# Picking expert ids from 16-bit one-hot products and an addition tree, with three later stages moved earlier

**Profiler page.** The page is one execution under the profiler, slowest core; times in us unless marked ns, Lnnn a source line. Parts: engine busy times, 40 slices in busy tenths (PEclk is TensorE's granted clock), DMA queues, the critical chain, the costliest instruction groups (busy, mean ns, idle before and its releaser), DMA issues.

```text
span 3605.6 us, 60883 instructions
## 1 busy us (share of the span) xinstructions
PE 3477.3 (96%) x19206; PEld 3172.2 (88%) x19206; DVE 3057.3 (85%) x5845; ACT 1584.9 (44%) x2335; POOL 1391.9 (39%) x1140
## 2 busy tenths in 40 slices
PE   6999999999999999999999999999999999999999
PEld 5766777999999989999977677789999999999999
DVE  6899877999888778888868998779988897888888
ACT  3465434444555433333345644344455554333333
POOL 0000003576666644554500000035856664445442
PEclk9999999999999999999999999999999999999999
DMA  5111263467999999999921122624689999999998
GB/s 193 65 53 58 71 250 118 131 198 252 366 374 353 317 335 347 347 338 349 323 77 59 48 70 88 256 100 149 197 286 378 353 352 326 350 347 341 334 346 282
DMA packets 408599, 863.47 MB, mean 239 GB/s; under 512 B 165520, under 2 KB 231056, under 8 KB 407952
## 3 DMA queue, kind: packets, MB, share of 16 engines
q1 hardware_dynamic: 297456, 539.62, 44.3%
q0 software_dynamic: 73728, 268.47, 20.8%
q10 hardware_dynamic: 37152, 52.45, 3.9%
HBM read 774.41 MB, written 85.98 MB: 239 GB/s over the span
## 4 chain that ended last, share of the span: by engine, by line
issue 58%; POOL 24%; PE 15%; DMA 1%; POOLq 1%; DVE 0%; SPq 0%; ACT 0%; ACTq 0%; DVEq 0%
POOL gbuf L539 10%; POOL w_lo L523 7%; POOL spare L553 7%; PE ps L843 4%; PE ps L844 4%; PE ps L845 4%; DMA raw<-stream 1%; PE ps L589 1%; PE ps L590 1%; PE ps L591 1%; POOLq L552 0%; DMA gbuf<-u_rows,ids_u 0%; POOLq L551 0%; DVE w_lo L1791 0%; DMA gelu_scratch<-g_out 0%
## 5 line engine op out<-in xcount | busy, mean ns | idle before, releaser
L907 ACT CAST w_hi<-raw 128x1024 fp32r<-128x1024 f32 x680 | 715.7, 1055 | 898.7 <-DMA raw<-stream 852.5
L589 PE MATMUL ps<-h_hi,w_hi 128*128 128x384 f32 (+1 forms) x2944 | 1066.7, 362 | 14.1 <-DVE w_lo L1716 11.3
L591 PE MATMUL ps<-h_hi,w_lo 128*128 128x384 f32 (+1 forms) x2944 | 1038.6, 353 | 0.0
L590 PE MATMUL ps<-h_lo,w_hi 128*128 128x384 f32 (+1 forms) x2944 | 1037.8, 353 | 0.0
L843 PE MATMUL ps<-cf_hi,w_hi 128*128 128x384 f32 x2048 | 692.8, 338 | 19.8 <-DVE w_lo L1791 12.7
L845 PE MATMUL ps<-cf_hi,w_lo 128*128 128x384 f32 x2048 | 690.3, 337 | 0.0
L844 PE MATMUL ps<-cf_lo,w_hi 128*128 128x384 f32 x2048 | 690.2, 337 | 0.0
L553 POOL TENSOR_TENSOR spare<-spare 128x1 f32<-128x1 f32 x504 | 333.5, 662 | 794.1 <-DVE y_sp L1770 500.1
L589 PEld LDWEIGHTS ps<-h_hi,w_hi 128*128 128x128 f32 x2944 | 555.7, 189 | 72.2 <-DVE w_lo L1716 16.5
L590 PEld LDWEIGHTS ps<-h_lo,w_hi 128*128 128x128 f32 x2944 | 556.3, 189 | 39.0 <-issue 5.7
L591 PEld LDWEIGHTS ps<-h_hi,w_lo 128*128 128x128 f32 x2944 | 555.3, 189 | 37.7
(11 more groups left out here) (254 smaller groups left out, 4661.5 us busy)
## 6 DMA issues: line engine op xcount, KB each, us to landing
raw<-stream SPq DMA_DIRECT2D x682, 512.0 KB
gelu_scratch<-g_out ACTq DMA_DIRECT2D x256, 192.0 KB
cg<-gelu_scratch SPq DMA_DIRECT2D x256, 192.0 KB
c_scratch<-stage SPq DMA_DIRECT2D x64, 512.0 KB
cg<-c_scratch SPq DMA_DIRECT2D x256, 128.0 KB
qT<-ada SPq DMA_DIRECT2D x32, 512.0 KB
cgate<-ada SPq DMA_DIRECT2D x32, 512.0 KB
w_rows<-ada SPq DMA_DIRECT2D x32, 512.0 KB
```

Of the source, the lines that this page charges most:

```text
L589: nc.tensor.matmul(ps[:, b, 0:n], wh, hi[:, c, t0:T], start=c == 0, stop=False)
L590: nc.tensor.matmul(ps[:, b, 0:n], wh, lo[:, c, t0:T], start=False, stop=False)
L591: mm = nc.tensor.matmul(ps[:, b, 0:n], wl, hi[:, c, t0:T], start=False, stop=c == C - 1)
L907: nc.scalar.copy(w_hi[:, s], raw[:, s]).then_inc(hi_done, 1)
```

**Timings so far.**

| What | us |
|---|---|
| Time, median of 3 runs | 3598.56 (3594.27 to 3604.35) |
| Time of the profiled execution | 3607.47 |
| Its span | 3605.6 |
| PE busy in it | 3477.3 (96%) |
| DVE busy in it | 3057.3 (85%) |
| Layer 0: first transpose of h ahead of U tile 0 | at 667.1 |
| Layer 0: DVE begins the candidates of routing block 0 | at 683.3 |
| Layer 0: ids of block 0 written | at 721.2 to 723.7 |
| Layer 0: DVE's first low part of a U tile | at 835.7 |

**Computes.**

```python
s = jnp.einsum('thpd,hpnd->thpn', q, sub_keys)
s_half, i_half = lax.top_k(s, 16)
cand_s = (s_half[:, :, 0, :, None] + s_half[:, :, 1, None, :]).reshape(T, 8, 256)
cand_i = (i_half[:, :, 0, :, None] * 128 + i_half[:, :, 1, None, :]).reshape(T, 8, 256)
top_s, pos = lax.top_k(cand_s, 16)
ids = jnp.take_along_axis(cand_i, pos, axis=-1)
gates = jax.nn.softmax(top_s, axis=-1)
a = jax.nn.gelu(jnp.einsum('chkd,cd->chk', u_tab[ids], x))
y = jnp.einsum('chk,chkd->cd', gates * a, v_tab[ids])
```

**Change tried.** The two passes of compare, multiply and sum in 32 bits become one pass over both key tables in 16 bits, with the sum done as four additions of halves. The U tile from which DVE makes the low parts goes from 40 to 28, the start of the gathers from 20 to 12, the first coefficient group from 43 to 31, and the groups spread over 87 tiles in place of 75.

```diff
-U_ROUTE = 40
-C_FIRST, C_TILES = 43, 75
+U_ROUTE = 28
+C_FIRST, C_TILES = 31, 87
...
-EXP_TILES = (8, 16, 24, 33)
+EXP_TILES = (8, 13, 19, 25)
...
-GATHER_TILE = 20
+GATHER_TILE = 12
...
-        eq = at("eq", base + 32 * KB, [P, RH * TOPK, TOPK])
+        eq = at("eq", base + 32 * KB, [P, 2, RH, TOPK, TOPK], F16)
...
-                    mark(nc.vector.tensor_copy(i16f[:], i16[:, tt]))
+                    mark(nc.vector.tensor_copy(i16h[:].rearrange("t p h k -> t h p k"),
+                                               i16[:, tt].rearrange("t (h p) k -> t h p k", p=2)))
+                    mark(nc.vector.tensor_copy(places[:], iota[:, 0:TOPK]))
...
-                    for p in range(2):
-                        mark(nc.vector.tensor_tensor(
-                            eq[:], abf[:, p].rearrange("t (k o) -> t k o", o=1).broadcast_to([P, RH * TOPK, TOPK]),
-                            con[:, K_IOTA:K_IOTA + TOPK].rearrange("t (o a) -> t o a", o=1)
-                            .broadcast_to([P, RH * TOPK, TOPK]), ALU.is_equal))
+                    mark(nc.vector.tensor_copy(ab_two[:], abf[:].rearrange("t p (k o) -> t p k o", o=1)
+                                               .broadcast_to([P, 2, RH * TOPK, 2])))
+                    settle()
+                    n = 2 * RH * TOPK
+                    mark(nc.vector.tensor_tensor(
+                        eq[:].rearrange("t p h k (a b) -> t (p h k) a b", b=2),
+                        ab_two[:].rearrange("t p k (o b) -> t (p k) o b", o=1).broadcast_to([P, n, TOPK // 2, 2]),
+                        places[:].rearrange("t (o a b) -> t o a b", o=1, b=2).broadcast_to([P, n, TOPK // 2, 2]),
+                        ALU.is_equal))
+                    settle()
+                    e3 = eq[:].rearrange("t p h k a -> t (p h) k a")
+                    mark(nc.vector.tensor_tensor(
+                        e3, e3, i16h[:].rearrange("t p h (o a) -> t (p h) o a", o=1).broadcast_to([P, 2 * RH, TOPK, TOPK]),
+                        ALU.mult))
+                    settle()
+                    e2 = eq[:].rearrange("t p h k a -> t (p h k) a")
+                    for half in (8, 4, 2):
+                        mark(nc.vector.tensor_tensor(e2[:, :, 0:half], e2[:, :, 0:half], e2[:, :, half:2 * half], ALU.add))
                         settle()
-                        i4 = i16f[:].rearrange("t (h p) a -> t h p a", p=2)[:, :, p]
-                        e4 = eq[:].rearrange("t (h k) a -> t h k a", h=RH)
-                        mark(nc.vector.tensor_tensor(
-                            e4, e4, i4.rearrange("t h (o a) -> t h o a", o=1).broadcast_to([P, RH, TOPK, TOPK]),
-                            ALU.mult))
-                        settle()
-                        mark(nc.vector.tensor_reduce(routed[:, tt, p], eq[:], AX, ALU.add))
-                        settle()
+                    mark(nc.vector.tensor_tensor(routed[:, tt, 0:2].rearrange("t p (k o) -> t (p k) o", o=1),
+                                                 e2[:, :, 0:1], e2[:, :, 1:2], ALU.add))
+                    settle()
```

More of the change, by code:

```diff
@@ L62 @@
 GATE_UP = 32768.0
-TOP_STEPS = RH * 45 + NB * 65 + 2
+TOP_STEPS = RH * 45 + NB * 67 + 2
 I_K, I_V, I_Q = 2 * EARLY, 2 * EARLY + 2, 2 * EARLY + 4
@@ L254, in build_trunk @@
         i16 = at("i16", base + 28 * KB, [P, NB, 2 * RH, TOPK], U32)
-        eq = at("eq", base + 32 * KB, [P, RH * TOPK, TOPK])
+        eq = at("eq", base + 32 * KB, [P, 2, RH, TOPK, TOPK], F16)
         cand = at("cand", base + 40 * KB, [P, RH, CAND])
         small = base + 48 * KB
-        i16f = at("i16f", small, [P, 2 * RH, TOPK])
+        i16h = at("i16h", small, [P, 2, RH, TOPK], F16)
+        places = at("places", small + 512, [P, TOPK], F16)
+        ab_two = at("ab_two", base + 44 * KB, [P, 2, RH * TOPK, 2], F16)
         t16 = at("t16", small + 1024, [P, RH, TOPK])
```

**Predicted.** PE was taken to bound the kernel, so only its idle time could be won: 8 to 10 us per layer, less 0 to 4 us of stall, about 13 us in all. Forecast 3584 us, range 3568 to 3612 us.

**After the run.** The edit cost 1.2% of the run time.

| | before | changed kernel |
|---|---|---|
| Median, us | 3601.45 (3594.27 to 3612.53, 4 runs) | 3640.48 (3637.22 to 3649.3, 4 runs) |
| Span of the profiled execution | 3605.6 | 3640.1 |
| Ratio | | 1.0115 (95% interval 1.0097 to 1.0133) |

The kernel became slower by 1.15%, 39 us between the medians. The two layers share it alike, and all of it arises in the stage of the U tiles. The table gives the profiled executions: the U stage from the transposes of h (the first in layer 0, the last in layer 1) to the first matmul with V, the V stage from there to its last matmul.

The account below looks back on a forecast made before the run.

Parts of the forecast that it names:

- the strongest way to the other side: 16-bit operations wait oftener for POOL, saving some 25 us per layer; low parts 20 us late; about 3620 us; slower: 0.18.
- PE bounds the kernel and DVE's savings count only through PE's idle time: PE busy 152.96 of 153 us while DVE routes, 402.01 of 414 us in the coefficient stage; its work doesn't change.
- The new code costs 8.5 us per block alone: DVE's routing: compare and product about 2.7 us each, four additions and copy about 3 us, some 8.5 us per block.
- With waits for POOL 10 to 12 us per block in place of 20.0, so 32 to 40 us saved per layer: DVE's routing with waits beside POOL: 10 to 12 us per block, saving 8 to 10 us each, 32 to 40 us per layer.
- Routing 5 to 15 us late, partly absorbed, 0 to 4 us of stall: At U tile 28 routing may end 5 to 15 us late; one or two tiles of run-ahead absorb part, leaving 0 to 4 us.
- 8 to 10 us per layer back in the coefficient stage: Groups over 87 tiles give PE back 8 to 10 us of its 11.7 us of waits per layer there.
- the V stage stays: The stage of the V tiles is PE's and its time doesn't change.

**Why the prediction was wrong.**

The forecast was 3584 us, a gain of 15 us (its own sum gives about 13); the measurement is a loss of 39 us. The mechanism of the loss was named in the prediction, as the strongest way to the other side: more waits for POOL, and so late low parts from DVE. It was given 3620 us, which was too little: it still had the routing save some 25 us per layer.

Two words for what follows. Routing is DVE's choice of the expert ids and gates for four blocks of tokens, one after the other. The split is the U tile from which on DVE, done with the routing, makes the low parts of the weights that POOL made until then.

**The main cause.** The split and the coefficient groups were moved 12 U tiles, 50 us per layer, earlier, and three of ACT's exponentials by 3, 5 and 8 tiles, while the routing on DVE that they depend on became hardly shorter (4.1 us in layer 0 with the old places). With the old arithmetic and the moved places the kernel took 1.76% more than before, with U stages 29.6 and 33.3 us longer; with the new arithmetic and the old places the U stages took 1.5 and 3.0 us less than before. With the new arithmetic and places fitted to the routing's real pace (split at tile 36) the stage of the U tiles took 605.5 and 602.8 us, as before the change (605.8 and 602.9 us), where the changed kernel took 625.5 and 622.7 us.

**That PE bounds the kernel and DVE's savings count only through PE's idle time** held. The loss is PE's idle time and what its clock loses by it: 22.8 and 7.8 us in the 153 us of layer 0 that cover the routing, of which the stage behind it gave a part back.

**The new code costs 8.5 us per block alone** was right: uncontended its operations take 2.29 + 2.29 + 1.23 + 0.70 + 0.62 + 0.63 us, and the copy 0.43 us, 8.2 us in all.

**With waits for POOL 10 to 12 us per block in place of 20.0, so 32 to 40 us saved per layer** is the step that failed. It leaves 1.5 to 3.5 us for waits; with the new arithmetic in the old places they were 10.2 us, against 6.3 us with the old arithmetic. The waits don't shrink with the work, they come per operation. An operation of DVE that met a low part of POOL (2.4 us alone) mostly became some 2.1 us longer, whatever its own size: with POOL at work throughout, additions of 512 elements took 2285 ns on average and 619 ns alone. Before, each block had four operations that could wait and two sums that didn't; now it has seven that can. They took 18.4 us against 20.0 us per block, and DVE's first low part came 4.1 us earlier, not 32 to 40. The Trainium skill states a rule for this in "SBUF — State Buffer", section "Who interferes with whom": a DVE instruction with two inputs in SBUF contends with a GpSimd instruction that reads SBUF, and a reduction on trn2 doesn't. The trace agrees: all 16 of the old sums kept their 2.29 us, also those that POOL's low parts overlapped, while the compares and products of both kernels, and the new additions, could take 2.1 us more there (a product 4.37 in place of 2.29 us).

**Routing 5 to 15 us late, partly absorbed, 0 to 4 us of stall** failed with it. With the split at 28 and the exponentials placed later PE stood 24.5 us in one piece at the split, in place of 0 to 4 us. In the changed kernel the routing ended 20 us earlier than before (815.4 against 835.7 us), since the stalled chain left POOL idle and DVE undisturbed: POOL was busy 77.6 of the 153 us, against 113.5. The prediction also looked for the stall only at the split. It came first at ACT's exponentials, which need scores from the routing and hold back the high parts of later tiles behind them in ACT's order, and so POOL's low parts: ACT waited 25.9 us in layer 0 and PE 18.9 us behind it. Each of the two is enough alone. With the exponentials placed later and the split left at 28 the kernel took 3637.04 us; with the exponentials early and the split at 40 it took 3668.46 us. With only the gathers put back it took 3647.83 us, so they aren't the cause.

**8 to 10 us per layer back in the coefficient stage** was near: PE's idle time from 850 to 1250 us fell from 11.6 to 4.1 us in layer 0. That is a third of the idle time added ahead of it.

**That the V stage stays** held for this kernel (5.3 and 0.3 us shorter), but not for others of the study: with the new arithmetic alone it took 6.2 and 3.8 us more, which is why that kernel is 0.32% slower although its U stages are shorter, and with the fitted places 13.2 and 6.9 us more, which left that kernel 0.61% slower. What makes DVE's pauses there longer or shorter is open. No kernel of the study was faster than the one before.

**What to carry to other kernels.**

Where DVE runs two-input operations on SBUF while POOL works on SBUF too, count operations and not elements: halving the bytes saved little here, as the operations that can wait went from four to seven. A reduction may be the cheaper instruction, as it kept its 2.29 us; one input alone is no guard, for the small cast went from 0.43 to 2.57 us. Before work is moved earlier, read the pace of what it waits for from the trace with the neighbour engines at work, and look for every engine that meets it in its program order, not only for the one that uses the result. Move the places only by what a run of the new arithmetic alone has shown as saved.

**What the runs showed of the hardware that was not expected.**

- DVE and POOL took turns: POOL's low part took 2.4 us alone and 3.99 us with DVE's compare ahead of it, DVE's product 2.29 us alone and 4.37 us behind that low part.
- A loss grows by the clock: the idle 22.8 us of PE took another 7.8 us with them. After a stall of 5.0 us the granted clock was 0.50 when PE started again, and matmuls that PE did while busy were slower too (110 in 20 us instead of 115).
- DVE's pauses in the V stage, 140 us apart and without any wait in the profile, ranged from 0.4 us to 10.7 us among kernels that run the same code there. Those of 9.3 and 10.7 us cost PE 4.9 and 6.5 us; single ones of 2.8 and 3.8 us cost it nothing, and one of 4.6 us cost 2.7 us.
